# Expert layers by expert: 64 slots each, two experts side by side, weights used as loaded

### What does this kernel compute?

```python
D_MODEL, SEQ, DEPTH = 1024, 256, 2
N_GROUPS, EXPERTS_PER_GROUP, D_EXPERT, EXPERT_TOPK = 4, 4, 512, 2
...
def hier_moe(x, w_rg, b_rg, w_re, b_re, w_gate, w_up, w_down):
    B, S, D = x.shape
    G, E = N_GROUPS, EXPERTS_PER_GROUP
    t = x.reshape(-1, D)
    g_prob = jax.nn.softmax((t @ w_rg).astype(jnp.float32) + b_rg, axis=-1)
    g_val, g_idx = lax.top_k(g_prob, 1)
    e_logits_all = jnp.einsum('td,gde->tge', t, w_re).astype(jnp.float32) + b_re
    e_logits = jnp.take_along_axis(e_logits_all, g_idx[:, :, None], axis=1)[:, 0]
    e_val, e_idx = lax.top_k(e_logits, EXPERT_TOPK)
    e_w = jax.nn.softmax(e_val, axis=-1)
    within = jnp.sum(jax.nn.one_hot(e_idx, E) * e_w[..., None], axis=1)
    group_w = jax.nn.one_hot(g_idx[:, 0], G) * g_val
    combine = (group_w[:, :, None] * within[:, None, :]).astype(x.dtype)
    y = jnp.zeros_like(t)
    for g in range(G):
        hg = jax.nn.silu(jnp.einsum('td,edf->tef', t, w_gate[g])) * jnp.einsum('td,edf->tef', t, w_up[g])
        y = y + jnp.einsum('tef,efd->td', hg * combine[:, g, :, None], w_down[g])
    return y.reshape(B, S, D)
```

### What does the change do?

In the expert layers, experts are handled one by one with 64 slots each, no longer by group with 128. Two experts form a pair, and each step handles one 256-column half of both: the left 64 columns of TensorE's array hold the slots of one expert, the right 64 those of the other, and each has its own weights as moving operand and its own half of the output's partitions. The products are single full float32 products of the weights as they were loaded; the rounded copies and the differences of these weights are no longer made. The weights of two steps (12 MB) have buffers: one set in the staging buffers and in a part of `proj`, the other where the high and low copies otherwise lie. They are filled from the residual stage on that stands ahead of an expert layer. The gather and the scatter are run once for each of 8 pairs, not of 4 groups. The splits of the block that follows an expert layer are made behind its last step. The branch is taken by 64 tokens of an expert, not by 128 of a group.

```diff
-SLOT0, PICK0, GATED0 = 0, 1024, 2048
-WI0 = 56
+SLOTS = P // 2
+ALL = GROUPS * EXPERTS
+PAIRS = ALL // 2
+HALVES = MOE_UNITS // PAIRS // 2
+STEPS = HALVES * PAIRS
+PICK0, SLOT0, PICKW0, GATED0, HIDDEN0 = 0, 2048, 2816, 3328, 3840
+SEL0, RANK0 = 192, 224
 HEADS0 = 144
-Z0 = 4096
-GROUP_UNITS = MOE_UNITS // GROUPS
+Z0, X0 = 6144, 7168
...
+        with ExitStack() as experts:
+            pair_w = [experts.enter_context(nc.sbuf_tensor(f"pair_w{i}", [P, WP * PIECE], F32)) for i in range(2)]
+            pair_d = [experts.enter_context(nc.sbuf_tensor(f"pair_d{i}", [P, DP * PIECE], F32)) for i in range(2)]
         high_w, low_w = sb("high_w", WP * PIECE, F32R), sb("low_w", WP * PIECE, F32R)
         high_d, low_d = sb("high_d", DP * PIECE, F32R), sb("low_d", DP * PIECE, F32R)
...
+        def moe_wide(u, i):
+            if u == 0:
+                return stage_w[:, :] if i else proj[:, 0:WP * PIECE]
+            return pair_w[i][:, :]
+        def moe_down(u, i):
+            if u == 0:
+                return stage_d[:, :] if i else proj[:, WP * PIECE:(WP + DP) * PIECE]
+            return pair_d[i][:, :]
+        def moe_x(q):
+            return tmp[:, KC * P:2 * KC * P] if q % 2 else proj[:, X0:X0 + KC * P]
+        def picks(q, t):
+            return qk[:, PICK0 + t * ALL * SLOTS + q * P:][:, 0:P]
+        def weighted(q, t):
+            return qk[:, PICKW0 + (q % 2) * S + t * P:][:, 0:P]
+        def slots(q):
+            return qk[:, SLOT0 + (q % 3) * S:SLOT0 + (q % 3 + 1) * S]
+        def scatter_bank(i):
+            return bank[(2, 3, 7, 2)[i]]
+        def z_half(half):
+            return proj[:, Z0 + half * WIDE:Z0 + (half + 1) * WIDE]
...
+            def load_pair(m, v, experts=range(2)):
+                q, u = v // HALVES, v % HALVES
+                step, last = STEPS * m.moe + v, m.wide - 1
+                unit = [MOE_UNITS * m.moe + 2 * HALVES * q + HALVES * i + u for i in range(2)]
+                for p in range(WP):
+                    for i in experts:
+                        if v >= HALVES:
+                            sp.wait_ge(used_mw[i], WP * (step - HALVES) + p + 1)
+                        elif u:
+                            sp.wait_ge(used_w, WP * last + p + 1)
+                        elif i:
+                            sp.wait_ge(split_lw, WP * last + p + 1)
+                        sp.dma_start(moe_wide(u, i)[:, p * PIECE:(p + 1) * PIECE],
+                                     dram["wide"][m.wide + unit[i], p, :, :]).then_inc(landed_mw[u][p], 16)
+                for p in range(DP):
+                    for i in experts:
+                        if v >= HALVES:
+                            sp.wait_ge(used_md[i], DP * (step - HALVES) + p + 1)
+                        elif m.moe:
+                            sp.wait_ge(used_md[i], DP * STEPS * m.moe)
+                        sp.dma_start(moe_down(u, i)[:, p * PIECE:(p + 1) * PIECE],
+                                     dram["down"][unit[i], p, :, :]).then_inc(landed_md[u][p], 16)
...
+                if s.kind == "residual" and moe_of(s) is not None:
+                    m = PLAN[PLAN.index(s) + 3]
+                    blocks = 2 * s.halves
+                    for i in range(1, blocks):
+                        load_wide(s.wide + i, moes=m.moe)
+                        if i == s.halves:
+                            sp.wait_ge(turned, 4 * PLAN[PLAN.index(s) + 2].turn)
+                            load_pair(m, 0, range(1))
+                elif s.kind in ("linear", "residual", "attention"):
...
+                elif s.kind == "gated" and s.moe is not None:
+                    for v in range(STEPS):
+                        load_pair(s, v, range(0 if v else 1, 2))
+                    load_wide(s.wide, moes=s.moe + 1, behind=s.moe)
...
+            def next_wide(s, p):
+                act.wait_ge(used_mw[0], WP * (STEPS * s.moe + STEPS - 1) + p + 1)
+                high_wide(s.wide, p)
...
+                def pick(e0, n):
                     for t in range(T):
+                        at = PICK0 + t * ALL * SLOTS + e0 * SLOTS
+                        rank = tmp[:, RANK0 + t * ALL + e0:][:, 0:n].rearrange("p (e n) -> p e n", n=1)
+                        ins = vec.tensor_tensor(qk[:, at:at + n * SLOTS].rearrange("p (e n) -> p e n", e=n),
+                                                iota.broadcast_to([P, n, SLOTS]), rank.broadcast_to([P, n, SLOTS]),
+                                                ALU.is_equal)
+                    ins.then_inc(way.picked, 1)
+                def weigh(q):
+                    if q >= 2:
+                        dve.wait_ge(way.gathered, 3 * (q - 1))
+                    for t in range(T):
+                        w = comb[:, t * ALL + 2 * q:][:, 0:2].rearrange("p (e n) -> p e n", n=1)
+                        ins = vec.tensor_tensor(weighted(q, t).rearrange("p (e n) -> p e n", e=2),
+                                                picks(q, t).rearrange("p (e n) -> p e n", e=2),
+                                                w.broadcast_to([P, 2, SLOTS]), ALU.mult)
+                    ins.then_inc(way.picked, 1)
...
-                            mm = three(bank[4][:, :], xhv[:, x, 0:P], xlv[:, x, 0:P], high_w[:, w], low_w[:, w],
-                                       c == 0, c == KC - 1)
...
-                def down(u, g, first=False, last=False, pieces=range(DP)):
-                    pe.wait_ge(hidden_low, s.down + u + 1)
-                    hh, hl = hidden_at(u)
-                    for p in pieces:
-                        pe.wait_ge(split_ld, DP * (s.down + u) + p + 1)
-                        for half in range(2):
-                            x = slice(p * P, (p + 1) * P)
-                            w = slice(p * PIECE + half * WIDE, p * PIECE + (half + 1) * WIDE)
-                            mm = three(bank[2 * (g % 2) + half][:, :], hh[:, x], hl[:, x],
-                                       high_d[:, w], low_d[:, w], first and p == 0, last and p == DP - 1)
-                        mm.then_inc(used_d, 1)
...
             def sparse(s):
                 way = ways[s.moe]
+                steps = STEPS * s.moe
+                def gather(q):
+                    pe.wait_ge(way.picked, 3 if q else 1)
+                    if q:
+                        pe.wait_ge(way.x_left, q)
+                        pe.wait_ge(way.x_right, q)
+                        pe.wait_ge(way.slots_kept, q)
+                    if q >= 3:
+                        pe.wait_ge(way.added, 4 * (q - 2))
                     for k in range(KC):
                         for t in range(T):
+                            mm = pe.matmul(bank[2 + k // 4][:, (k % 4) * P:(k % 4 + 1) * P],
+                                           yv[:, t, k * P:(k + 1) * P], picks(q, t), start=t == 0, stop=t == T - 1)
                         if k % 4 == 3:
                             mm.then_inc(way.gathered, 1)
+                    pe.wait_ge(way.picked, q + 3 if q else 2)
                     for t in range(T):
+                        mm = pe.transpose(bank[7][:, t * P:(t + 1) * P], weighted(q, t), ident[:, :])
+                    mm.then_inc(way.gathered, 1)
+                def wide(v):
+                    q, u = v // HALVES, v % HALVES
+                    if u == 0:
+                        pe.wait_ge(way.x_left, q + 1)
+                        pe.wait_ge(way.x_right, q + 1)
+                    if v >= 2:
+                        pe.wait_ge(way.gated, v - 1)
                     for p in range(WP):
+                        if v and p == 1:
+                            turn_hidden(v - 1)
+                        pe.wait_ge(landed_mw[u][p], 32 * (PAIRS * s.moe + q + 1))
                         for k in range(KP):
                             c = KP * p + k
+                            for i in range(2):
+                                half = slice(i * SLOTS, (i + 1) * SLOTS)
+                                mm = pe.matmul(bank[4 + v % 2][half, :], moe_x(q)[:, c * P:(c + 1) * P][:, half],
+                                               moe_wide(u, i)[:, c * WIDE:(c + 1) * WIDE], start=c == 0, stop=c == KC - 1)
+                                if k == KP - 1:
+                                    mm.then_inc(used_mw[i], 1)
+                def turn_hidden(v):
+                    pe.wait_ge(way.gated, v + 1)
+                    if v:
+                        pe.wait_ge(way.kept, v)
                     for c in range(DP):
                         o = GATED0 + FU + c * P
                         mm = pe.transpose(bank[6][:, c * P:(c + 1) * P], qk[:, o:o + P], ident[:, :])
+                    mm.then_inc(way.turned, 1)
+                def down(v):
+                    q, u = v // HALVES, v % HALVES
+                    pe.wait_ge(way.kept, v + 1)
+                    if u == 0 and q:
+                        pe.wait_ge(way.z_left, q)
+                        pe.wait_ge(way.z_right, q)
+                    for p in range(DP):
```

(189 more changed lines are left out.)

338 lines of the change are left out of this document (150 added, 188 removed).

### What does the profiler show before the change?

How to read it: one execution, slowest core, us unless ns; L and a number is a source line. 1 busy time by engine, 2 the same in 40 slices (tenths; PEclk the granted TensorE clock), 3 DMA queues, 4 the chain that set the end, 5 groups by cost and what they waited for, 6 DMA issues and landing times.

```text
span 2835.1 us, 38950 instructions
## 1 busy us (share of the span) xinstructions
PE 2673.9 (94%) x12618; PEld 2188.7 (77%) x12618; DVE 1765.9 (62%) x2440; ACT 1445.8 (51%) x2041; POOL 59.7 (2%) x86
## 2 busy tenths in 40 slices
PE   8997999998899979999999989999999999999998
PEld 6876777777777757788887878788778887778786
DVE  5646898856788966656455555645554555565654
ACT  4544676644666755544444434544544544544543
POOL 0000000000000010000000000000000000000000
PEclk9998999999999989999999999999999999999999
DMA  7544998834688964345553305555453654443653
GB/s 246 178 161 165 343 337 311 329 134 141 229 313 318 345 232 159 124 149 191 187 178 126 119 30 186 167 196 179 161 169 130 215 179 149 159 136 127 207 189 107
DMA packets 149961, 546.03 MB, mean 193 GB/s; under 512 B 17031, under 2 KB 17232, under 8 KB 149720
## 3 DMA queue, kind: packets, MB, share of 16 engines
q1 hardware_dynamic: 144664, 526.04, 53.7%
q0 software_dynamic: 4912, 17.43, 2.1%
q10 hardware_dynamic: 272, 1.05, 0.1%
HBM read 543.39 MB, written 2.63 MB: 193 GB/s over the span
## 4 chain that ended last, share of the span: by engine, by line
PE 82%; DVE 9%; ACT 4%; issue 3%; DMA 1%; POOL 1%; DVEq 0%; POOLq 0%; ACTq 0%; SPq 0%
PE bank L1689 24%; PE bank L1691 23%; PE bank L1690 23%; DVE low_w L906 3%; PE bank L1767 2%; PE bank L1887 1%; PE bank L2142 1%; DMA stage_w<-in_wide 1%; PE bank L1900 1%; DVE low_d L912 1%; PE bank L2188 1%; PE bank L2204 1%; DVE y L958 1%; PE bank L2112 1%; ACT tmp L742 1%
## 5 line engine op out<-in xcount | busy, mean ns | idle before, releaser
L906 DVE TENSOR_TENSOR low_w<-stage_w,high_w 128x1024 fp32r<-128x1024 f32 x784 | 944.3, 1221 | 403.1 <-ACT high_w L537 376.0
L1689 PE MATMUL bank<-high_w,xh 128*128 128x512 f32 x2624 | 1057.3, 403 | 37.2 <-DVE xl L919 10.4
L1691 PE MATMUL bank<-high_w,xl 128*128 128x512 f32 x2624 | 1032.2, 393 | 0.0
L1690 PE MATMUL bank<-low_w,xh 128*128 128x512 f32 x2624 | 1031.6, 393 | 0.0
L537 ACT ACTIVATE high_w<-stage_w 128x1024 fp32r<-128x1024 f32 x784 | 822.2, 1058 | 235.3 <-PE bank L1691 205.9
L1689 PEld LDWEIGHTS bank<-high_w,xh 128*128 128x128 f32 x2624 | 498.7, 190 | 158.2 <-issue 41.8
L1691 PEld LDWEIGHTS bank<-high_w,xl 128*128 128x128 f32 x2624 | 498.3, 190 | 107.7
L1690 PEld LDWEIGHTS bank<-low_w,xh 128*128 128x128 f32 x2624 | 499.6, 190 | 98.5 <-issue 0.5
L912 DVE TENSOR_TENSOR low_d<-stage_d,high_d 128x1024 fp32r<-128x1024 f32 x216 | 255.5, 1222 | 46.5 <-ACT high_d L544 46.5
L1689 PE MATMUL bank<-high_d,hidden_h 128*128 128x512 f32 x576 | 224.9, 390 | 2.8 <-DVE low_d L912 2.8
L1691 PE MATMUL bank<-high_d,hidden_l 128*128 128x512 f32 x576 | 224.3, 389 | 0.0
(11 more groups left out here) (256 smaller groups left out, 1858.2 us busy)
## 6 DMA issues: line engine op xcount, KB each, us to landing
stage_w<-in_wide SPq DMA_DIRECT2D x784, 512.0 KB, 4.7
stage_d<-in_down SPq DMA_DIRECT2D x216, 512.0 KB, 4.6
gain<-in_gains POOLq DMA_DIRECT2D x19, 512.0 KB, 4.8
skew<-bias_dram POOLq DMA_DIRECT2D x1, 1536.0 KB, 15.0
h<-in_x SPq DMA_DIRECT2D x2, 512.0 KB, 4.4
proj<-in_hg_consts POOLq DMA_DIRECT2D x1, 1024.0 KB, 6.7
proj<-skew POOLq DMA_DIRECT2D x1, 1024.0 KB, 12.6
tmp<-in_mem POOLq DMA_DIRECT2D x1, 1024.0 KB, 7.1
```

What stands on the lines that cost most here:

```text
L906: vec.tensor_tensor(low_w[:, w], stage_w[:, w], high_w[:, w].bitcast(F32), ALU.subtract)\
L1689: pe.matmul(o, hi, wh, start=start, stop=False)
L1690: pe.matmul(o, hi, wl, start=False, stop=False)
L1691: return pe.matmul(o, lo, wh, start=False, stop=stop)
```

### How long did it take before?

| | before |
|---|---|
| median of 3 runs | 2837.89 us (2836.75 to 2838.09) |
| the profiled execution's own time | 2836.96 us |
| span of the profile | 2835.1 us |
| TensorE products (PE) busy | 94% |
| VectorE (DVE) busy | 62% |
| ScalarE (ACT) busy | 51% |
| share of PE in the chain that ended last | 82% |
| moved by DMA | 546.03 MB, 193 GB/s on average |

### What was predicted before the run?

TensorE was taken to bound both expert layers, transfers close behind: each falls 47 us to 263, less 4 us for later splits, so 2 x 43 = 86 us less, 2752 us, within 2685 to 2890 us.

### Faster or slower?

New time over old: 0.950, so faster.

The changed kernel took 2693.36 us (2690.47 to 2699.26, four runs) against 2837.32 us: a ratio of 0.950, with an interval from 0.948 to 0.953. That is 144 us less. In the two profiles the two expert layers are 73.5 and 72.9 us shorter.

The account below looks back on a forecast made before the run.

Parts of the forecast that it names:

- That TensorE bounds the expert layers: Both expert layers before the change: TensorE busy 38.84 of 40 us in the first, DMA share 0.98 close behind.
- the splits were hardly on the path: Expert layers: VectorE and ScalarE lose the splits, which were taken to be hardly on the path; no gain priced.
- That the two column halves run side by side: Changed expert products: 16 steps cost 182 us; the rival, halves one after the other, 438 us a layer, about 3100 us.
- TensorE's need after the change, 256 us: Each changed expert layer: products 182 us, gathers 35, scatters 30 and some 9 of transposes, about 256 us.
- The price of a full float32 product, 0.95 us: Expert products: 0.95 us each, taken from 32 scatter products of 64 records in 30.4 us.
- The transfers' need, 247 us: Each changed expert layer: 100.7 MB less 12.6 loaded ahead leaves 88 MB, 247 us at 356 GB/s.
- That TensorE and the transfers nearly tie, at 263 us a layer: Each changed expert layer: 256 and 247 us, neither hiding entirely behind the other, give 263 us, 47 less.
- The layer before: First expert layer of the old kernel: start 253.43, end put at 563, so 310 us.
- The following block's splits, no longer made ahead, 4 us: Block behind an expert layer: its splits are no longer made ahead, costing some 4 us against the gain.
- The loading ahead: Each changed expert layer: 12.6 of its 100.7 MB are loaded ahead and taken off the transfers' bytes.

### Why was the prediction right in its direction and mis-sized by 59 us?

The forecast was 2752 us, 86 us less than before; the kernel took 2693.4 us, 144 us less. The range, 2685 to 2890 us, held the time near its lower end.

**The main cause.** An expert layer fell from 315.5 to 242.0 us because two limits of nearly the same size were taken away together. (A unit is 256 hidden columns of one expert, 3 MB of weights. The splits of a piece of it are its high part, ScalarE's rounded copy, and its low part, VectorE's difference.) The first limit was TensorE: three products with 128 columns became one full float32 product on 64 columns, and two experts run side by side on the two halves of the array, 10.6 us for two units against 16.3 us of products before (2 x 36 x 0.227). The second was a loop of 8.46 us a unit in which each staging piece waited for its transfer, its high part and its low part before it was refilled. Both parts of the change are needed. With the splits gone and all buffers in place, but one expert issued after the other, the kernel took 2841.4 us: no gain at all. With TensorE's products in the old kernel cut to a third, it took 2842.89 us: no gain either, with some 10 us a layer lost to a lower clock. With VectorE's low parts alone cut to a quarter it took 2814.27 us, 20 us less, and a unit 8.41 us, TensorE's own time; with both cut a unit fell from 8.66 to 7.68 us and the kernel to 2777.43 us. The change removes the loop twice over, by the splits that are gone and by a second set of buffers; which of the two would have been enough is not shown.

**That TensorE bounds the expert layers: half right.** It was busy for 303 of 315.5 us, but it did not bound them alone. The prediction also said that the splits were hardly on the path. They lay on a path of the same length: on the prediction's reading, products cut to a third would have been forecast to gain, and they gained nothing. VectorE's 269 busy us of 315.5 did not show this; the loop's length did, a transfer of 5.5 to 5.9 us and the two splits behind it. That this did no harm to the sum was luck: the change happens to remove both.

**That the two column halves run side by side: right.** Their records start 0.01 to 0.04 us apart, and issuing one expert wholly ahead of the other cost 148 us. The Trainium skill's page "TensorE: Matmul & The Clock Gate", section "Part 3: Packing small matmuls — row/col tiling", states that matmuls on different column groups run concurrently, with 2.38 times the speed for three tiles of 32 columns; the trace agrees, with two float32 products in the 0.86 us that one takes by itself.

**TensorE's need after the change, 256 us: too high by 20.** The price of a full float32 product, 0.95 us, came from scatters, runs of 8 records with a tail each. In long runs a record, half a product, takes 0.43 us, and the 12 pairs of products of a step (one unit of each of two experts) 10.6 us, not 11.4: 170 us in a layer for 182. Gathers and scatters took 8 x (3.77 + 3.63) = 59 us for the forecast 65. In all TensorE was busy for 235.8 us.

**The transfers' need, 247 us: the wrong number.** 356 GB/s was taken as what the transfers can do, with a DMA share of 0.98 beside it. It was what the old kernel asked for. The changed kernel moved 409 GB/s, and so did the old one, between gather and scatter, when its products and low parts were cut. At that rate 88 MB take 215 us. The Trainium skill's page "HBM Reference", section "Specifications (TRN2)", states that a core streaming alone measures well above its share of 358 GB/s, about 425; the 409 GB/s here agree, with one core in use.

**That TensorE and the transfers nearly tie, at 263 us a layer: this step failed with the two above.** TensorE's 236.5 us of chain and the transfers' 215 are not a tie. The layer took 242.0 us, and with half the bytes still 233.8: waiting for weights costs 8 us. The layer before was 315.5 and not 310 us, so the fall was 73.5 us where 47 were forecast.

**The following block's splits, no longer made ahead, 4 us: nearly free.** Behind the first layer, from the end of its last scatter to the next block's first product, it takes 8.3 us (496.76 to 505.07) where it took 7.9 (568.91 to 576.79).

**The loading ahead** of a layer's first 12.6 MB of weights was taken off the transfers as if it were all gain. Without it the kernel took 2716.77 us: 12 us a layer, not the 31 us that 12.6 MB need at 409 GB/s, which fits a layer paced mostly by TensorE and not by the queue. It also has a price that the prediction put at nothing: with it the first layer's products start at 254.74 us, without it at 250.71.

### What carries over to other kernels?

A DMA share near 1 and a TensorE near 100% busy may both be true while a third thing, a loop through a buffer that holds one unit, is as long: add up transfer, copies and refill for one unit, and compare that with the products of a unit before pricing a change to either. A rate is a limit only if something shows that the kernel wanted more; look for the highest rate that any stretch or variant reaches. Where a stationary operand needs only 64 columns, issue two independent products alternately on the two halves: the order of issue alone was worth 148 us here.

### What did the runs show of the hardware?

The DMA share does not tell what is left: in units of the old kernel it read 0.98 at 356 GB/s and in the changed one 1.03 at 409 GB/s, a share 5% higher for 15% more bytes.

With one expert issued wholly ahead of the other, TensorE started the second expert's records on the idle half while three of the first's, ahead of them in the program, had not started. The Trainium skill's page "TensorE: Matmul & The Clock Gate", section "Part 3: Packing small matmuls — row/col tiling", says that matmuls start and end in program order, with no reordering; this trace differs (330.65 us for a product of the second expert, 331.08, 331.51 and 331.94 us for products of the first), and the measurement decides, as far as the starts go. The overlap was short: about four records at a change of expert, not a whole step.

Cutting TensorE's work in the old kernel lowered its granted clock in the layer to 0.73 on average, that is, part of the time at 1.2 GHz and not at 2.4, with TensorE idle for 113 of 318.6 us. The layer's four scatters then took 23.2 us and not 15.2, the last one 6.58 and not 3.86.
